# Down projection of the second feed-forward layer: seven block products for two column groups, with token sums by GpSimd

**Trace summary.** The page is one execution under the profiler, slowest core; times in us unless marked ns, Lnnn a source line. Parts: engine busy times, 40 slices in busy tenths (PEclk is TensorE's granted clock), DMA queues, the critical chain, the costliest instruction groups (busy, mean ns, idle before and its releaser), DMA issues.

```text
span 1726.2 us, 28347 instructions; the slowest of 8 cores (1724.8 to 1726.2 us)
## 1 busy us (share of the span) xinstructions
PE 1674.4 (97%) x8476; PEld 786.8 (46%) x8476; DVE 1093.6 (63%) x1949; ACT 578.5 (34%) x1037; POOL 631.8 (37%) x812
## 2 busy tenths in 40 slices
PE   4898999999999999999999999999999999999998
PEld 2444455544444444444444444444454444444443
DVE  4655667576656656677666666666766755555558
ACT  4356776322403304322222222222342132130333
POOL 3313666500000000367677677677882000000002
PEclk9999999999999999999999999999999999999999
DMA  8722022231314311333224225224216222221004
GB/s 237 118 40 40 14 34 42 45 70 25 55 25 68 61 20 31 62 64 50 41 40 74 41 35 79 41 32 77 34 26 98 38 42 43 37 50 25 13 1 196
DMA packets 67282, 93.49 MB, mean 54 GB/s; under 512 B 46400, under 2 KB 46656, under 8 KB 67136
## 3 DMA queue, kind: packets, MB, share of 16 engines
q0 software_dynamic: 16704, 60.82, 21.9%
q1 hardware_dynamic: 50144, 30.76, 7.4%
q10 hardware_dynamic: 288, 0.10, 0.0%
HBM read 133.60 MB, written 8.39 MB: 82 GB/s over the span
## 4 chain that ended last, share of the span: by engine, by line
PE 90%; DVE 4%; issue 2%; DMA 1%; ACT 1%; POOL 1%; DVEq 0%; POOLq 0%; ACTq 0%; SPq 0%
PE pm L779 57%; PE pm L789 27%; PE pm L1009 1%; PE pm L1004 1%; PE pm L784 1%; DMA h<-x 1%; DVE h L1193 1%; PE pm L1000 1%; ACT junk L1047 0%; DVE arena L1503 0%; PE pm L991 0%; DMA wring<-wtiles 0%; DVE pm L1395 0%; DVE hnT L1225 0%; DVE arena L1263 0%
## 5 line engine op out<-in xcount | busy, mean ns | idle before, releaser
L779 PE MATMUL pm<-wring,arena 128*128 128x512 bf16 x2176 | 497.6, 379 | 0.2 <-issue 0.2
L1193 DVE TENSOR_TENSOR h<-pm,h 128x512 f32<-128x512 f32 x416 | 285.1, 689 | 196.9 <-PE pm L779 195.8
L779 PE MATMUL pm<-hnT,wring 128*128 128x512 bf16 (+1 forms) x1408 | 324.7, 384 | 11.3 <-DVE hnT L1225 8.4
L779 PEld LDWEIGHTS pm<-wring,arena 128*128 128x128 bf16 x2176 | 211.9, 98 | 252.1 <-issue 1.2
L779 PE MATMUL pm<-wring,hnT 128*128 128x512 bf16 x1280 | 300.6, 380 | 0.0
L1519 POOL DMA_DIRECT2D wring<-wtiles x116 | 64.7, 566 | 643.0 <-PE pm L789 357.5
L789 PE MATMUL pm<-hnT,wring 128*128 128x512 f16 x960 | 235.9, 379 | 3.6 <-DVE pm L1395 1.3
L779 PEld LDWEIGHTS pm<-hnT,wring 128*128 128x128 bf16 (+1 forms) x1408 | 137.7, 99 | 175.3 <-issue 20.1
L779 PEld LDWEIGHTS pm<-wring,hnT 128*128 128x128 bf16 x1280 | 122.3, 98 | 133.4 <-issue 1.0
L1395 DVE TENSOR_TENSOR pm<-pm,arena 128x512 f32<-128x512 f32 x80 | 56.0, 700 | 151.4 <-PE pm L789 151.4
L789 PEld LDWEIGHTS pm<-hnT,wring 128*128 128x128 f16 x960 | 93.1, 98 | 119.3 <-issue 10.1
(11 more groups left out here) (133 smaller groups left out, 1971.4 us busy)
## 6 DMA issues: line engine op xcount, KB each, us to landing
wring<-wtiles POOLq DMA_DIRECT2D x116, 512.0 KB, 8.0
h<-x SPq DMA_DIRECT2D x16, 512.0 KB, 9.1
out<-arena SPq DMA_DIRECT2D x16, 512.0 KB, 2.6
arena<-arena SPq DMA_TRANSPOSE x80, 2.4
xn<-positions SPq DMA_DIRECT2D x4, 256.0 KB, 4.9
arena<-ret_norm_w SPq DMA_DIRECT2D x4, 256.0 KB, 8.5
wring<-norm_final_w SPq DMA_DIRECT2D x1, 512.0 KB, 4.1
smask<-c_smask SPq DMA_DIRECT2D x1, 256.0 KB, 12.3
```

The lines of the kernel that those rows point to most:

```text
L779: mm = eng.matmul(out, lhsT=lhs[i], rhs=rhs[i], start=i == 0, stop=i == n - 1)
L1193: bk.release(eng.tensor_tensor(out=hs, in0=bk.of(*use)[:, :], in1=hs, op=ALU.add), *use)
```

**Timings so far.**

| | before |
|---|---|
| runs | 1729.45, 1763.45, 1915.69 us |
| profiled execution, its own time | 1727.73 us |
| its span, slowest core | 1726.2 us (all cores 1724.8 to 1726.2) |
| TensorE busy | 1674.4 us, 97% |
| VectorE busy | 1093.6 us, 63% |
| ScalarE busy | 578.5 us, 34% |
| GpSimd busy | 631.8 us, 37% |
| chain that ended last | PE 90%, DVE 4%, issue 2% |

**Computes.**

```python
def reference(x, ...):                          # x (8, 2048, 1024)
    h = x
    for layer in range(2):
        hn = rmsnorm(h, norm_mix_w[layer])
        ...                                     # layer 0: conv and recurrence, layer 1: retention
        h = h + mix
        hn = rmsnorm(h, norm_ffn_w[layer])
        gate, up = jnp.split(hn @ ffn_w_in[layer], 2, axis=-1)      # 1024 -> 2 x 2816
        h = h + (jax.nn.silu(gate) * up) @ ffn_w_out[layer]         # 2816 -> 1024
    return rmsnorm(h, norm_final_w)
```

**Change tried.** For the second feed-forward layer and its second and third column group (`DOWN7 = {1: (1, 2)}`), the steps "down" are replaced by eight units of a pair of token tiles each. One tile of a pair is called even, the other odd; the inner dimension is split into the two 128-row halves of each block of 256, the output into its two halves of 512 columns. A unit has seven products d1 to d7 of three matmuls each instead of 24 matmuls. d5 is added twice by VectorE, to the second half of the even and of the odd tile; d2, d3, d4 and d7 once each; d1 and d6 are copied by ScalarE from one PSUM bank into another, on which later products accumulate. Sums of weights (`dweight`, VectorE, during the products of the group) and of tokens (`dsum`, in blocks of two pairs; the first block by VectorE, the others by GpSimd) are new. `aT` and the down weights of this layer become fp16. The ring has eight slots in this layer; the other four hold the sums.

```diff
+DOWN7 = {1: (1, 2)}
+PAIR_BANKS = (6, 7, 0, 1)
...
     outer = SUM_SLOTS + inner[start:] + inner[:start]
+    outer1 = [outer[(second - last + k) % NS] for k in range(8)]
...
+            if gi in DOWN7.get(l, ()):
+                continue
...
+    def down_sums(l, gi, b, which):
+        if b < T // 4:
+            for k in which:
+                yield ("dsum", l, gi, b, k)
...
+                if pairs and ch[3] != grp[0]:
+                    at = 2 * (2 * (ch[2] - 2) + q)
+                    for li, k in weights[at:at + 2]:
+                        yield ("dweight", l, gi, li, k)
...
+        if pairs:
+            for p in range(T // 2):
+                key = (l, gi, p)
+                b = p // 2
+                yield ("d1", key)
+                yield from behind_first(l)
+                if p == 0:
+                    yield from down_sums(l, gi, 0, (0, 2))
+                yield from behind_second(l)
+                if p == 0:
+                    yield from down_sums(l, gi, 0, (1, 3))
+                yield ("d5", key)
+                yield ("d2", key)
+                yield ("d6", key)
+                yield from behind_last(l)
+                if p % 2 == 0:
+                    yield from down_sums(l, gi, b + 1, (0, 1, 2, 3))
+                if p == T // 2 - 2:
+                    yield from weight_sums(l, next(i for i, c in enumerate(chunks(l)) if c[1] == gi + 1), (2, 3))
+                flow[l] = [("pair", key), flow[l][0]]
+            return
...
+    free_slots, free_tags = down_slots()
+
+    def sums_of_three(slot, o):
+        return ring[:, slot, o:o + 768].bitcast(PROD).rearrange("p (c s) -> p c s", c=3)
+
+    sd = [[sums_of_three(free_slots[2 * b + k // 2], 768 * (k % 2)) for k in range(2)] for b in range(2)]
+    for b in range(2):
+        sd[b].append(sums_of_three(free_slots[2 * b + 1], 0))
+    pieces = [ring[:, free_slots[2 * b], 1536:2048] for b in range(2)]
+    pieces += [ring[:, free_slots[2 * b + 1], o:o + 512] for b in range(2) for o in (768, 1280)]
+    pieces += [smask[:].bitcast(BF16)[:, o:o + 512] for o in (0, 512)] + [junk[:, 0:512]]
+    td = [[pieces[3 * k + li].bitcast(PROD) for li in range(3)] for k in range(3)]
...
+    def token_sums(eng, engine, l, gi, b, k):
+
+        nl = len(ffn_groups()[gi])
+        at, pr = act_of(l), 2 * b
+        even, odd = pair_tokens(pr, 0, 256), pair_tokens(pr, 1, 256)
+        a11, a12 = at[:, 0:2 * nl:2, even], at[:, 1:2 * nl:2, even]
+        a21, a22 = at[:, 0:2 * nl:2, odd], at[:, 1:2 * nl:2, odd]
+        s1, s2, s4 = (x[:, 0:nl, :] for x in sd[b % 2])
+        for j in range(2 * nl):
+            for half in range(2):
+                engine.wait_ge(*up_ready(l, gi, j, 2 * (pr // 4) + half))
+        if b >= 2:
+            engine.wait_ge(*bk.filled("d3", (l, gi, pr - 3)))
+        elif gi > DOWN7[l][0]:
+            engine.wait_ge(*bk.filled("d3", (l, gi - 1, T // 2 - 3 + 2 * b)))
+        else:
+            for tag in free_tags:
+                engine.wait_ge(*bk.filled(*w_done[tag]))
+        if k > 0:
+            engine.wait_ge(*dsum_done(l, gi, b, 2 if k == 3 else 0))
+        if k == 0:
+            return eng.tensor_tensor(out=s1, in0=a21, in1=a22, op=ALU.add)
+        if k == 1:
+            return eng.tensor_tensor(out=a21, in0=a11, in1=a21, op=ALU.subtract)
+        if k == 2:
+            return eng.tensor_tensor(out=s2, in0=s1, in1=a11, op=ALU.subtract)
+        return eng.tensor_tensor(out=s4, in0=a12, in1=s2, op=ALU.subtract)
...
+            elif s[0] in ("d1", "d2", "d3", "d4", "d5", "d6", "d7"):
+                l, gi, pr = s[1]
+                grp = ffn_groups()[gi]
+                at, q = act_of(l), pr // 4
+                even, odd = pair_tokens(pr, 0), pair_tokens(pr, 1)
+                p = bk.take(pe, {"d1": 3 + pr % 2, "d2": 3 + pr % 2, "d5": 5, "d3": 2}.get(s[0], pair_bank(pr)), *s)
+                for jp in grp:
+                    pe.wait_ge(*w_at(("ffo", l, jp)))
+                if s[0] == "d1":
+                    for li in range(len(grp)):
+                        pe.wait_ge(*up_ready(l, gi, 2 * li, 2 * q))
+                    lhs = [at[:, 2 * li, even] for li in range(len(grp))]
+                    rhs = [down_quarter(l, jp, 0, 0) for jp in grp]
+                elif s[0] == "d2":
+                    pe.wait_ge(*bk.freed("d1", s[1]))
+                    for li in range(len(grp)):
+                        pe.wait_ge(*up_ready(l, gi, 2 * li + 1, 2 * q))
+                    lhs = [at[:, 2 * li + 1, even] for li in range(len(grp))]
+                    rhs = [down_quarter(l, jp, 1, 0) for jp in grp]
+                elif s[0] == "d3":
+                    pe.wait_ge(*bk.freed("d6", s[1]))
+                    pe.wait_ge(*dsum_done(l, gi, pr // 2, 3))
+                    lhs = [down_sum(pr, 2, li) for li in range(len(grp))]
+                    rhs = [down_quarter(l, jp, 1, 1) for jp in grp]
+                elif s[0] == "d4":
+                    pe.wait_ge(*bk.freed("d7", s[1]))
+                    pe.wait_ge(dweight_ok, dweight_ok.at(l, gi, len(grp) - 1, 3))
+                    for li in range(len(grp)):
+                        pe.wait_ge(*up_ready(l, gi, 2 * li + 1, 2 * q + 1))
+                    lhs = [at[:, 2 * li + 1, odd] for li in range(len(grp))]
+                    rhs = td[2]
+                elif s[0] == "d5":
+                    pe.wait_ge(*dsum_done(l, gi, pr // 2, 0))
+                    pe.wait_ge(dweight_ok, dweight_ok.at(l, gi, len(grp) - 1, 0))
+                    lhs = [down_sum(pr, 0, li) for li in range(len(grp))]
+                    rhs = td[0]
+                elif s[0] == "d6":
+                    pe.wait_ge(*bk.freed("d1", s[1]))
+                    pe.wait_ge(*dsum_done(l, gi, pr // 2, 2))
+                    pe.wait_ge(dweight_ok, dweight_ok.at(l, gi, len(grp) - 1, 2))
+                    lhs = [down_sum(pr, 1, li) for li in range(len(grp))]
+                    rhs = td[1]
+                else:
+                    pe.wait_ge(*bk.freed("d6", s[1]))
+                    pe.wait_ge(*dsum_done(l, gi, pr // 2, 1))
+                    pe.wait_ge(dweight_ok, dweight_ok.at(l, gi, len(grp) - 1, 1))
+                    lhs = [at[:, 2 * li, odd] for li in range(len(grp))]
+                    rhs = [down_quarter(l, jp, 0, 1) for jp in grp]
+                for li in range(len(grp)):
+                    mm = eng.matmul(p[:, :], lhsT=lhs[li], rhs=rhs[li], start=s[0] in ("d1", "d5") and li == 0, stop=li == len(grp) - 1,
+                                    skip_group_check=True)
+                bk.fill(mm, *s)
...
-                p = bk.take(pe, (3, 5, 4, 0, 1, 2)[(2 * t + half) % 6] if l in SEVEN else bank6(), *s)
+                p = bk.take(pe, down_bank(l, gi, 2 * t + half), *s)
...
+            elif s[0] == "d1":
+                act.wait_ge(*bk.filled(*s))
+                if s[1][2] >= 2:
+                    act.wait_ge(*bk.freed(*part_before(s[1], 4, "4")))
+                bk.release(eng.activation(out=bk.ps[pair_bank(s[1][2])][:, :], in_=bk.of(*s)[:, :], func=AF.Copy, scale=1.0), *s)
+            elif s[0] == "d6":
+                act.wait_ge(*bk.filled(*s))
+                act.wait_ge(*bk.freed(*part_before(s[1], 1, "3")))
+                bk.release(eng.activation(out=bk.ps[2][:, :], in_=bk.of(*s)[:, :], func=AF.Copy, scale=1.0), *s)
...
+            elif s[0] == "dweight":
+                _, l, gi, li, k = s
+                jp = ffn_groups()[gi][li]
+                dve.wait_ge(*w_at(("ffo", l, jp)))
+                if gi > DOWN7[l][0]:
+                    dve.wait_ge(*bk.filled("d4", (l, gi - 1, T // 2 - 1)))
+                else:
+                    for tag in free_tags:
+                        dve.wait_ge(*bk.filled(*w_done[tag]))
+                    dve.wait_ge(mean_sq, mean_sq.at(F1, T - 1))
+                if k == 0:
+                    to, ops = td[0][li], (down_quarter(l, jp, 0, 1), down_quarter(l, jp, 0, 0))
+                elif k == 1:
+                    dve.wait_ge(dweight_ok, dweight_ok.at(l, gi, li, 0))
+                    to, ops = down_quarter(l, jp, 0, 1), (down_quarter(l, jp, 1, 1), down_quarter(l, jp, 0, 1))
+                elif k == 2:
+                    dve.wait_ge(dweight_ok, dweight_ok.at(l, gi, li, 0))
+                    to, ops = td[1][li], (down_quarter(l, jp, 1, 1), td[0][li])
+                else:
+                    dve.wait_ge(dweight_ok, dweight_ok.at(l, gi, li, 2))
+                    to, ops = td[2][li], (down_quarter(l, jp, 1, 0), td[1][li])
+                dweight_ok.mark(eng.tensor_tensor(out=to, in0=ops[0], in1=ops[1], op=ALU.subtract), l, gi, li, k)
+            elif s[0] == "dsum" and s[3] == 0:
+                dsum_dve.mark(token_sums(eng, dve, *s[1:]), *s[1:])
+            elif s[0] in ("d2", "d3", "d4", "d7"):
+                pr = s[1][2]
+                if s[0] in ("d3", "d7"):
+                    dve.wait_ge(*bk.freed("d5", s[1]))
```

(135 more changed lines are left out.)

**Estimate beforehand.** The prediction took TensorE to bound the kernel in the replaced down stages and the product stage ahead. 1727.7 us before, less 10.3 for 48 matmuls, plus 2 for waits, was given as 1719.5 us, range 1714 to 1733.

**Outcome.** New time over old: 0.9962, so close to no change.

The changed kernel takes 1723.62 us (median of seven runs, lowest 1722.51), the kernel before 1731.83 us in the same comparison (median of seven, lowest 1728.42). The ratio 0.9962 (95% interval 0.9948 to 0.9976) leaves out the slow runs, three of the seven before (1763.45 us and more) and one of the seven after (1876.4 us), so it is not the quotient of the two medians. The change makes the kernel 4 to 9 us faster, 6.6 us at the ratio, which is well within 2%. The profiled execution took 1722.87 us with a span of 1721.1 us, 5.1 us less than the span before.

The account below looks back on a forecast made before the run.

Parts of the forecast that it names:

- start value: Whole kernel: the time before the change, 1727.7 us, from which the forecast subtracted the gain.
- What is won: Two replaced down stages: 48 fewer matmuls at 0.215 us on a full TensorE save 10.3 us, all there is to win.
- 2 us for the start of the pairs and small waits: Start of the pairs, VectorE's first-block sums between the last products' additions, and small waits on its additions: 1 us a group.
- VectorE 92% full in the pairs: Each pair of token tiles: six additions from PSUM take VectorE 4.15 us of TensorE's 4.5 us, without much reserve.
- GpSimd's four sums take 6.5 to 7.6 of the 9.0 us of two pairs: Replaced stages: one GpSimd sum of 768 elements takes 1.6 to 1.9 us, so four fit in two pairs' time.
- strongest rival: Replaced stages: GpSimd sums take 3 us each, a block 12 instead of 9 us, some 18 us waiting; 1735 us, no separate chance.
- Weight sums and the ring of eight cost nothing: Product stage: VectorE's weight differences, 5 us a group, cost nothing; eight weight slots instead of twelve, as the first layer already has.

**Why the prediction held, and which term of it was too small.**

The forecast was 1719.5 us in a range of 1714 to 1733, 0.5% faster. The measured time is 1723.62 us, ratio 0.9962: right in direction, with 6.6 us gained (4 to 9) where some 8 were forecast. Of the 4.1 us between the two times about 2.5 lie in the start value: the forecast subtracted from one execution of 1727.7 us, and by the ratio the kernel before stood at 1723.62 / 0.9962 = 1730.2 us in this comparison. (The forecast's terms, 1727.7 - 10.3 + 2, add up to 1719.4.) The forecast gain lies within the interval, so it is the traces and not the times that show which term was too small.

- **What is won.** The forecast took 48 matmuls x 0.215 us = 10.3 us as all there is to win, because TensorE had no idle time in these stages. It held. The trace after has 48 matmuls fewer and 9.8 us less TensorE work (1664.6 us instead of 1674.4). With all side changes kept but no stage replaced the kernel took what it took before (ratio 1.0005, interval 0.9996 to 1.0015), so no part of the gain is seen to come from them. With the stages replaced and GpSimd's first sums started later, which left 0.4 us of waits, the kernel was 10.3 us faster than before (ratio 0.994, interval 0.9927 to 0.9953).
- **The term that was too small: 2 us for the start of the pairs and small waits.** TensorE waited 4.9 us, on every core. This is the step that missed. The forecast thought of VectorE and GpSimd disturbing each other only as longer GpSimd sums through a whole stage. What happened is at the start of each replaced stage: VectorE makes the first block's sums while GpSimd makes the second's, both with their inputs in SBUF, and the one that starts second stands still until the other is done. In the first replaced stage two of VectorE's four sums took 1.39 and 1.99 us instead of 0.56 and its next multiplication 2.11 instead of 0.69; in the second one sum took 1.99 us and the multiplication 1.93. TensorE then waited for VectorE, the longest time (1.55 us) for an addition queued behind that multiplication. When GpSimd merely began its sums after these operations, they took 0.55 and 0.68 us, the waits fell from 4.9 to 0.4 us, and the time went from 0.9962 to 0.994 of the kernel before (intervals 0.9948 to 0.9976 and 0.9927 to 0.9953, which touch). Without GpSimd's sums altogether 0.4 us was left as well: that part is VectorE's own queue.
- **How the two engines held each other up.** In the trace each stretched VectorE operation has both inputs in SBUF, began while a GpSimd sum was running, took 1.39 to 2.11 us and ended 0.4 to 0.55 us behind that sum. A GpSimd sum took 1.96 us instead of 1.64 where VectorE had started first, and the additions from PSUM started every 0.6 us whether GpSimd ran or not. The Trainium skill, SBUF — State Buffer, section "Who interferes with whom", says that a VectorE instruction with two inputs in SBUF contends with a GpSimd instruction that reads SBUF, that whoever issues first has the shared ports for the whole instruction while the other fully blocks, and that a VectorE instruction with at most one SBUF input, outside its two-port modes, does not contend. The trace agrees, but for the two-port modes, which no run here tests.
- **VectorE 92% full in the pairs.** That was somewhat too high. The forecast took six additions at their duration of 0.69 us. Back to back they overlap and start every 0.6 us (two in 1.20 us), so a pair needs no more than 3.6 of its 4.5 us. A stretch of 17 us in the steady pairs of the changed kernel (1463 to 1480 us; groups of VectorE; busy, mean ns, idle before):

```profile
L1411 DVE TENSOR_TENSOR h<-pm,h 128x512 f32<-128x512 f32 x16 | 10.8, 688 | 2.6 <-PE pm L1154 2.4
...
L1653 DVE TENSOR_TENSOR h<-pm,h 128x512 f32<-128x512 f32 x8 | 5.2, 686 | 0.0
```

  VectorE is idle for 2.6 us of the 17, so it is 85% full, and nearly all of the idle time is spent waiting for TensorE, which is busy for all 17.00 us: VectorE follows and does not lead.
- **GpSimd's four sums take 6.5 to 7.6 of the 9.0 us of two pairs.** Right: a sum of 768 elements took 1.64 us in the median, four 6.6 us. Leaving GpSimd's sums out altogether left the same 0.4 us of waits as starting them later, so GpSimd was never too slow. The forecast's strongest rival, sums of 3 us each and a time of 1735 us, did not occur: 1.96 us was the longest, at the start of a stage only.
- **Weight sums and the ring of eight cost nothing.** Right: the twelve weight sums took 5.1 us in the product stage ahead, as forecast, where VectorE is busy for 43.14 instead of 39.94 of 73.00 us, and TensorE is as busy as before (72.75 of 73.00 us).

The main cause of the outcome: 48 matmuls less (10.3 us), of which 4.9 us were given back as waits of TensorE for VectorE at the start of the two replaced stages, 4.5 of them because GpSimd's first sums and VectorE's operations overlapped on SBUF.

**What to carry to other kernels.**

When work is split between VectorE and GpSimd, look at the few microseconds where both work from SBUF at once, not at the load of each over the stage: here VectorE had reserve in the stage and still cost TensorE 4.9 us. Look behind the stretched operation too: the longest wait (1.55 us) was for an addition from PSUM that was not slowed itself but stood behind one in VectorE's queue. GpSimd beside VectorE additions that read PSUM cost no wait; beside VectorE operations with two SBUF inputs, the one that started second stood still until the other was done. If GpSimd's first result is needed later than VectorE's, one wait that starts GpSimd afterwards returns the loss; here it made the kernel 10.3 us faster than before instead of 6.6.

**What the runs showed of the hardware.**

- A sum of 128x768 fp16 elements from and to SBUF took 1.64 us on GpSimd and 0.56 us on VectorE. With the other engine ahead of it, it took 1.96 us on GpSimd and up to 1.99 us on VectorE; a VectorE multiplication of 128x512 took up to 2.11 us instead of 0.69.
- VectorE additions of PSUM and SBUF (128x512 f32) lasted 0.69 us each, but started every 0.6 us back to back.
- One chip granted less of the clock in the feed-forward layers, with the same kernel. Two windows of core 3 there, with GpSimd's first sums started later (columns: busy us and instructions of PE, PEld, DVE, ACT and POOL, then the granted clock):

```profile
1460.00:1470.00 10.00, 9.56 (x45) 4.17 (x44) 6.05 (x11) 3.55 (x6) 1.05 (x2) 1.00 0.25 42
...
1480.00:1490.00 10.00, 10.00 (x40) 4.15 (x39) 7.08 (x11) 2.33 (x4) 7.52 (x5) 0.81 0.00 0
```

  At a granted clock of 1.00, which is 2.4 GHz, 45 matmuls start in 9.56 busy us; at 0.81 only 40 in 10. TensorE was busy without a gap in the 10 us before the second window too, where the clock was 0.93. Between the two feed-forward layers (800 to 1290 us) the same core had 1.00, and on the chip of the later runs the same kernel had 1.00 in the replaced stages. Why the two chips differ is open. The kernel before took 1793.37 us on that chip against 1728.83 us on the one of the later runs.
